# The experts' return: both tiles of places always, inside the expert's one branch, sums by halves

## The diff under test

The return always takes both tiles of places, with no branch of its own, and stands inside the expert's branch, which now holds the first product up, the return of the expert before and the rest of the expert. In the return, slot 0 of tile 0 goes first for both halves, and then each half is finished for both tiles; the sums follow that order.

```diff
-        def scatter_pe(x_of, second):
+        def return_slots(tile, half, slot):
+            cut, wide = slice(tile * P, (tile + 1) * P), slice(half * N, (half + 1) * N)
+            for part in (out_hi, out_lo):
+                last = pe.matmul(banks[4 + 2 * tile + half][:, :], from_slot[:, slot, cut], part[:, slot, wide],
+                                 start=slot == 0 and part is out_hi, stop=slot == 1 and part is out_lo)
+            return last
+
+        def scatter_pe(x_of):
+
             pe.wait_ge(from_made, x_of + 1)
-            for tile in range(TILES):
-                cut = slice(tile * P, (tile + 1) * P)
-                for half in range(2):
-                    wide = slice(half * N, (half + 1) * N)
-                    bank = banks[4 + 2 * tile + half]
-                    parts = [(slot, part) for slot in ((1, 0) if second else (0,)) for part in (out_hi, out_lo)]
-                    if tile == 0:
-                        pe.wait_ge(out_lo_made, 4 * x_of + (half + 3 if second else half + 1))
-                    elif half == 0:
-                        pe.wait_ge(out_lo_made, 4 * x_of + 4)
-                    for i, (slot, part) in enumerate(parts):
-                        last = pe.matmul(bank[:, :], from_slot[:, slot, cut], part[:, slot, wide],
-                                         start=i == 0, stop=i == len(parts) - 1)
-                    last.then_inc(scattered, 1)
+            for half in range(2):
+                pe.wait_ge(out_lo_made, 4 * x_of + half + 1)
+                return_slots(0, half, 0)
+            for half in range(2):
+                pe.wait_ge(out_lo_made, 4 * x_of + half + 3)
+                return_slots(1, half, 0)
+                for tile in range(TILES):
+                    return_slots(tile, half, 1).then_inc(scattered, 1)
...
             for x_of in range(EXPERTS):
                 with pe.If(branch_on(x_of)):
                     expert_up_pe(x_of, 0, True)
+                    if x_of:
+                        scatter_pe(x_of - 1)
+                    expert_pe(x_of, True)
                 with pe.Else():
                     expert_up_pe(x_of, 0, False)
-                if x_of:
-                    with pe.If(branch_on(x_of - 1)):
-                        scatter_pe(x_of - 1, True)
-                    with pe.Else():
-                        scatter_pe(x_of - 1, False)
-                with pe.If(branch_on(x_of)):
-                    expert_pe(x_of, True)
-                with pe.Else():
+                    if x_of:
+                        scatter_pe(x_of - 1)
                     expert_pe(x_of, False)
-            with pe.If(branch_on(EXPERTS - 1)):
-                scatter_pe(EXPERTS - 1, True)
-            with pe.Else():
-                scatter_pe(EXPERTS - 1, False)
+            scatter_pe(EXPERTS - 1)
...
         def sum_dve(x_of):
-            for tile in range(TILES):
-                for half in range(2):
+            for half in range(2):
+                for tile in range(TILES):
...
-                    dve.wait_ge(scattered, 4 * x_of + 2 * tile + half + 1)
+                    dve.wait_ge(scattered, 4 * x_of + 2 * half + tile + 1)
```

## The program it belongs to

```python
def moe_swiglu(h, router_w, w1, w3, w2):
    logits = (h @ router_w).astype(jnp.float32)
    top_v, top_i = lax.top_k(logits, TOP_K)
    probs = jax.nn.softmax(top_v, axis=-1)
    gates = jnp.sum(jax.nn.one_hot(top_i, N_EXPERTS, dtype=jnp.float32) * probs[..., None], axis=-2)
    ...
    for e in range(N_EXPERTS):
        y = y + gates[..., e:e + 1] * swiglu_2(h, w1[e], w3[e], w2[e])
    return y
```

## Where the time went without the edit

| what | value |
|---|---|
| median of 3 runs (lowest to highest) | 2549.3 us (2548.87 to 2550.04) |
| the profiled execution's time, and its span | 2545.19 us, 2543.9 us |
| TensorE matmul busy | 2361.8 us (93%), 11240 instructions |
| VectorE busy | 1887.3 us (74%) |
| ScalarE busy | 1410.7 us (55%) |
| DMA, mean over the span | 240 GB/s |
| the return's matmuls from out_hi, from out_lo | 32 and 32, 395 and 392 ns (medians) |
| the sums behind them on VectorE | 740 ns each |

### Its profile

The page is one execution under the profiler, slowest core; times in us unless marked ns, Lnnn a source line. Parts: engine busy times, 40 slices in busy tenths (PEclk is TensorE's granted clock), DMA queues, the critical chain, the costliest instruction groups (busy, mean ns, idle before and its releaser), DMA issues.

```text
span 2543.9 us, 27602 instructions
## 1 busy us (share of the span) xinstructions
PE 2361.8 (93%) x11240; PEld 1960.0 (77%) x11240; DVE 1887.3 (74%) x1898; ACT 1410.7 (55%) x1418; POOL 95.4 (4%) x114
## 2 busy tenths in 40 slices
PE   8998997998998999899699998979999999999997
PEld 6887786886887887688587887768787787777875
DVE  6766756677666675676676546768999999998997
ACT  5444644443443563334464435647777777777775
POOL 0000400000000220000100001000000000000000
PEclk9998998999999999899899998979999999999999
DMA  9764345765674444666435555349999899998995
GB/s 361 278 225 150 132 149 195 276 270 179 249 299 169 149 135 163 239 251 240 170 118 196 193 175 178 119 142 337 336 338 330 323 348 335 337 333 312 356 336 189
DMA packets 84769, 611.50 MB, mean 240 GB/s; under 512 B 9568, under 2 KB 9760, under 8 KB 14864
## 3 DMA queue, kind: packets, MB, share of 16 engines
q1 hardware_dynamic: 79488, 591.50, 63.1%
q0 software_dynamic: 5136, 17.92, 2.2%
HBM read 608.29 MB, written 1.10 MB: 240 GB/s over the span
## 4 chain that ended last, share of the span: by engine, by line
PE 72%; DVE 17%; ACT 6%; DMA 2%; issue 2%; POOL 0%; SPq 0%; DVEq 0%; ACTq 0%; POOLq 0%
PE bank L423 22%; PE bank L425 22%; PE bank L424 22%; DVE w_lo L1361 7%; ACT w_hi L1008 3%; DMA raw<-in_moe_up 2%; PE bank L470 1%; PE bank L547 1%; PE bank L891 1%; DVE xt_lo L1411 1%; DVE stats L1433 1%; PE bank L864 1%; PE bank L866 1%; PE bank L505 0%; DVE y L1680 0%
## 5 line engine op out<-in xcount | busy, mean ns | idle before, releaser
L1361 DVE TENSOR_TENSOR w_lo<-raw,w_hi 128x2048 fp32r<-128x2048 f32 x515 | 1177.6, 2294 | 329.9 <-ACT w_hi L1008 326.4
L1008 ACT ACTIVATE w_hi<-raw 128x2048 fp32r<-128x2048 f32 x515 | 981.3, 1912 | 259.0 <-PE bank L425 238.7
L423 PE MATMUL bank<-w_hi,xt_hi 128*128 128x512 f32 x1744 | 701.0, 402 | 36.3 <-DVE w_lo L1361 24.9
L424 PE MATMUL bank<-w_lo,xt_hi 128*128 128x512 f32 x1744 | 688.0, 394 | 0.0
L425 PE MATMUL bank<-w_hi,xt_lo 128*128 128x512 f32 x1744 | 687.4, 394 | 0.0
L423 PEld LDWEIGHTS bank<-w_hi,xt_hi 128*128 128x128 f32 x1744 | 333.7, 191 | 106.0 <-issue 33.2
L425 PEld LDWEIGHTS bank<-w_hi,xt_lo 128*128 128x128 f32 x1744 | 332.6, 191 | 72.1
L424 PEld LDWEIGHTS bank<-w_lo,xt_hi 128*128 128x128 f32 x1744 | 333.6, 191 | 65.5
L423 PE MATMUL bank<-w_hi,ht_hi 128*128 128x512 f32 x792 | 309.8, 391 | 12.7 <-DVE ht_lo L1401 7.3
L425 PE MATMUL bank<-w_hi,ht_lo 128*128 128x512 f32 x792 | 308.9, 390 | 0.0
L424 PE MATMUL bank<-w_lo,ht_hi 128*128 128x512 f32 x792 | 308.2, 389 | 0.0
(11 more groups left out here) (328 smaller groups left out, 2323.4 us busy)
## 6 DMA issues: line engine op xcount, KB each, us to landing
raw<-in_moe_up SPq DMA_DIRECT2D x176, 1024.0 KB, 5.8
raw<-in_ffn_up SPq DMA_DIRECT2D x88, 1024.0 KB, 8.4
raw<-in_moe_down SPq DMA_DIRECT2D x88, 1024.0 KB, 6.4
raw<-in_mix_in SPq DMA_DIRECT2D x60, 1024.0 KB, 5.0
ada_w<-in_ada SPq DMA_DIRECT2D x32, 1536.0 KB, 6.6
raw<-in_ffn_down SPq DMA_DIRECT2D x44, 1024.0 KB, 6.4
raw<-in_dense_up SPq DMA_DIRECT2D x22, 1024.0 KB, 5.0
raw<-in_mix_out SPq DMA_DIRECT2D x16, 1024.0 KB, 4.9
```

The costliest lines, as they stand in the source:

```text
L423: pe.matmul(dst, hi_l, hi_r, start=start, stop=False, skip_group_check=skip)
L424: pe.matmul(dst, hi_l, lo_r, start=False, stop=False, skip_group_check=skip)
L1008: act.activation(hi_unit(n), raw_unit(n), ACT.Copy).then_inc(hi_made, 1)
L1361: dve.tensor_tensor(lo_unit(n), raw_unit(n), hi_unit(n).bitcast(F32), ALU.subtract).then_inc(lo_made, 1)
```

## On the chip

Change in run time: +0.85%.

The changed kernel takes 2571.4 us (median of 4, 2567.29 to 2575.92) against 2549.7 before: 1.0085, 95% interval 1.0067 to 1.0103. That is 22 us slower, where 2555 us was forecast with 2564 as the upper end. The profiled execution took 2571.22 us.

The account below looks back on a forecast made before the run. TensorE was taken as the narrow bound. Per boundary 1.9 us of matmuls less 0.9 us hidden gave +1.0, say +0.7 us; seven gave +5 us, plus about 0.6 us at the end: 2555 us, range 2547 to 2564.

Parts of the forecast that it names:

- TensorE sets the pace in the experts' stage: In an expert's stretch TensorE narrowly sets the pace: busy 98.94 of 103 us, VectorE 95.51, DMA engines 91%.
- eight more matmuls per expert add 1.9 us of TensorE each time: In each expert's return, the second slot's eight matmuls, no longer skipped, take 0.234 us each, 1.9 us of TensorE.
- The 0.6 us that the sum gave to the longer return at the end: At the end, two more matmuls on each half after the last low part add about 0.6 us.
- the jump moves, and twelve matmuls ahead of it hide 0.9 us more of each hole than eight did: Jump moves to the expert's start; twelve matmuls (2.8 us) cover it instead of eight (1.9 us), hiding 0.9 us per hole.
- The reading of the holes as the long jump's: Behind the return, TensorE's issue holes before the first transpose, 11.5 us in seven places, come from jumping the two-tile body.
- The 0.9 us that the prediction gave to the short branch at the expert's start: Branch at the expert's start jumps over little, hides behind the last product down; only 0.9 us shows, in one place.

Follow-up runs that it names:

- the short return: Return of only the first tile of places (eight matmuls), against the no-branch kernel with sixteen: 2542.4 us, ratio 0.9985 to the kernel before the change.

## Review

### Why the prediction was wrong

The main cause: the change moved TensorE's long jump, over the expert's unused two-tile body, from behind the return to ahead of the expert's first product up, and there TensorE's stall stops VectorE too. VectorE's next work at that place is the hidden product of the expert's first turn, which is made from that first product up and which the transposes need. VectorE's wait ahead of it grew from 4.2 to 30.5 us, and the span from 2543.9 to 2569.9 us. The holes grew as well, from 13.0 to 21.0 us, 3.0 us a boundary. With the branch moved and no matmul added the kernel took 2572.4 us; with the branch taken out and all matmuls kept, 2541.0 us. The place counts by itself: 3.0 us of spare matmuls at each boundary, with no branch, took 2559.0 us ahead of the first product up and 2545.6 us behind the return.

Point by point:

- That TensorE sets the pace in the experts' stage: this step failed. It was read from busy shares of a whole expert (98.94 us of 103 against VectorE's 95.51). At the boundary the order is the other way: in 25 us around it VectorE was busy 24.3 and TensorE 23.2. From 1902.5 to 1923 us VectorE ran splits of weight units, low parts, the hidden product and the sums without a pause, and TensorE had the hole. An average over the stretch hid that.
- That eight more matmuls per expert add 1.9 us of TensorE each time, of which about 1.0 is left after what the branch gives back: counted rightly, priced wrongly. The longer return with the three old branches took 2551.8 us, a ratio of 1.0011 (0.9996 to 1.0025), and without branches the long return (2541.0 us) was no slower than the short one (2542.4 us). The matmuls filled time in which TensorE waited for VectorE's hidden product: without branches that wait is 20.6 us with the short return and 6.4 us with the long one. The 0.6 us that the sum gave to the longer return at the end was not measured by itself.
- That the jump moves, and twelve matmuls ahead of it hide 0.9 us more of each hole than eight did: this step failed, and it is the term that gave the wrong sum. The jump did move, but the holes grew: 21.0 us in all against 13.0 (11.5, 0.9 and 0.6 in the rows of issue), 3.0 us a boundary, with a second stall of 4.49 us in one. With the same longer return, moving the branch cost 19 us (ratio 1.0085 against 1.0011), where the sum took 0.9 us off at each boundary. Counting the matmuls queued ahead was no measure of how much of the jump is hidden. With the sixteen matmuls of the longer return ahead of the jump at its old place nearly all of it was hidden, 3.1 us left. Why the jump at the start takes longer was not settled.
- That a microsecond of hole is worth the same wherever it stands: the prediction did not say so, but its sum rested on it. The delay of 3.0 us by spare matmuls, with no jump and no hole, cost 16 us in seven places ahead of the first product up and 2.5 us behind the return, which can't be told from none. Behind the return the hidden product is already made, VectorE goes on with splits and the sums, and TensorE would have waited for VectorE anyway: its wait for hidden products is 20.6 us without the spare matmuls and 6.7 us with them there. Ahead of the first product up the hidden product can't be made, ScalarE waits for the buffers of weight units that this product frees (9.4 us at the longest), and VectorE, whose next instruction is the hidden product, stands.
- The reading of the holes as the long jump's was right. With no branch in the program no wait for issue is left in TensorE's rows of the experts. The 0.9 us that the prediction gave to the short branch at the expert's start stand elsewhere, 4.8 us behind a first transpose; at the starts of the kernel before no hole shows at all. The Trainium skill says in "Runtime: NRT & Kernel Launch", section "Instruction fetch mechanics", that a taken branch to a target outside the window of fetched pages stalls until the page is there; the holes agree with that, 1.1 to 3.4 us each at the start. The profile's instruction queue moved 106 packets with the one branch and 90 with none, but no row times a fetch.
- The rest of the 30 us between the changed kernel and the one without a branch, beyond the 16 us that 3.0 us of delay cost, goes in part with what follows the longest holes. At three boundaries TensorE's granted clock fell below full speed (0.82, 0.94 and 0.94), and there VectorE waited 18.9 us for 14.1 us of holes. At the other four, with the clock at 1.00, it waited 6.1 us for 7.0. In all its wait grew by 26.3 us, and by 17.4 us with the spare matmuls. This is read from one trace; no run takes the lower clock away and keeps the holes, and what is left was not taken apart.

That the sum came out 16 us low is the balance of these: the matmuls cost nothing that could be measured, and the moved jump cost far more than they were thought to. In the kernel before, with 13.0 us of holes, leaving out every branch gained about 4 us with the short return (ratio 0.9985, 0.9973 to 0.9997, with the sums by halves) and 8 us with the longer one (0.9968). In the changed kernel 21.0 us of holes cost 30 us.

### What to carry to other kernels

Before you move a stall, ask who can work during it. Here a stall behind the producer of a hand-over was largely hidden by what the next engine already had (2.5 us of 21 counted); the same stall ahead of that producer stopped both engines (16 us of 21 counted). And read what bounds the kernel from the rows at the very place that changes: the engine with the largest share over the stage had slack at the boundary, and the one without a pause there was the bound.

### What the runs showed of the hardware

In this trace a hole cost more than its length where TensorE's clock fell behind it. At the first boundary of the changed kernel TensorE stood 3.08 us and, two matmuls later, 4.49 us; the matmuls from there started 0.425 us apart for about ten of them, where 0.23 us is usual. In the changed kernel's timeline:

```profile
1807.39 0.77 PE L423 MATMUL bank<-w_hi,xe_hi 128*128 128x512 f32 x1 [3.08 <-issue]
1807.96 0.63 PE L424 MATMUL bank<-w_lo,xe_hi 128*128 128x512 f32 x1
1813.07 0.59 PE L425 MATMUL bank<-w_hi,xe_lo 128*128 128x512 f32 x1 [4.49 <-issue]
1813.46 0.63 PE L423 MATMUL bank<-w_hi,xe_hi 128*128 128x512 f32 x1
1813.88 0.63 PE L424 MATMUL bank<-w_lo,xe_hi 128*128 128x512 f32 x1
```

The granted clock around this boundary (the third figure from the end), before and after:

```profile
1799.00:1824.00 25.00, 23.36 (x103) 18.61 (x104) 24.35 (x23) 18.39 (x20) 0.00 (x0) 1.00 0.80 287
```

```profile
1801.00:1830.00 29.00, 21.09 (x79) 16.52 (x80) 18.91 (x19) 13.01 (x14) 0.00 (x0) 0.82 0.53 189
```

The 0.82 is a mixture of full speed and half (1.2 of 2.4 GHz). The Trainium skill names these two levels in "TensorE: Matmul & The Clock Gate", Part 1, and the step of 0.425 us for 512 columns agrees with the lower one. Ten matmuls at 0.2 us extra are 2 us at that boundary, an estimate. VectorE's wait for the hidden product was 10.1 us there, for 7.57 us of holes. Behind single holes of 3.09 and 3.42 us at two other boundaries six or seven matmuls had the same slow step (granted clock 0.94); behind one of 3.24 us the step stayed as usual, so not each hole brings it.
